# Transposed input from memory, earlier queries of the second head, and four of sixteen expert rows per tile summed on VectorE

## What was changed

The input comes a second time, transposed by the host (`x_turned`), with the weights of `a` and `b` laid out by channel tile. TensorE no longer transposes in the opening: VectorE multiplies the columns by the gain, TensorE starts on them without the norm's scale of each token, and that scale is put on later: TensorE spreads it over the partitions (`spread`), and VectorE multiplies the first three channel tiles' results by it (`scale_values`, `scale_gates`) and the columns themselves for all later products (`norm_columns`, copied back by `normed_back`). The rows of `x` are still loaded, after the columns.

The first head's query of the fourth tile takes the 32 stream tokens with it (`asked_with`), and a later head's queries are four pieces of 272 columns in place of two of 512 and one of 2 x 32; those of the second head stand two by two ahead of the first and the second group of virtual tile 2, where there was one ahead of each of three groups.

In virtual tiles 4 to 31 the last four of the sixteen rows are weighed and summed by VectorE, straight onto the token rows, behind the first group and the first selection of the next tile; ScalarE makes no diagonals for them and TensorE does not multiply them.

```diff
--- before
+++ after
-PROJ = 6
+PIECES = 4
+RAW = [(S_A, 0), (S_A, 1), (S_B, 0)]
+PROJ = PIECES + 3
...
-    order = turn("norm_t", 0) + turn("norm_t", 1) + turn("norm_t", 2) + glu(S_A, (0, 0), (1, 0)) + turn("norm_t", 3)
-    order += turn("norm_t", SAMPLE) + glu(S_A, (0, 1), (1, 1)) + glu(S_B, (0, 0), (0, 1), (1, 0), (1, 1))
+    early = [(c, i) for c in (0, 1) for i in range(2)]
+    order = glu(S_A, *early) + [("spread", 0), ("spread", 1)] + glu(S_B, *early)
     order += glu(S_A, *late) + glu(S_B, *late) + rows(S_Q, 0, 1) + rows(S_V, 0, 1, 2, SAMPLE) + rows(S_K, SAMPLE, 0)
...
-    return order + query(3) + sums(1, 0) + keys(3) + query(4) + sums(1, 1) + keys(4) + sums(1, 2) + sums(1, 3)
+    return order + query(3) + sums(1, 0) + keys(3) + sums(1, 1) + sums(1, 2) + keys(4) + sums(1, 3)
...
+def on_vector(n):
+
+    vt, k = divmod(n, TOPK)
+    return HT <= vt < PH * HT and k >= TOPK - GROUP
+
+
+SUMMED = [sum(not on_vector(m) for m in range(n + 1)) for n in range(VT * TOPK)]
+SUMMED_HERE = [n + 1 - summed for n, summed in enumerate(SUMMED)]
...
-            x_rows(0)
+            def turned_columns(i):
+                sp.dma_start(hT[:, :, i * HALF:(i + 1) * HALF], x_turned[i]).then_inc(s_xt[i], 16)
+
+            def glu_weights(s, first, last, signal):
+
+                cols = slice(first * KD * P, last * KD * P)
+                sp.dma_start(flat(w_ring[:, WEIGHT_ORDER.index(s)])[:, cols], flat(weights[s])[:, cols]).then_inc(signal, 16)
+
+            sp.dma_start(par[:, :], params).then_inc(s_par, 16)
+            turned_columns(0)
+            glu_weights(S_A, 0, 1, s_lead[S_A, 0])
...
+            for t in range(TILES):
+                x_rows(t)
+            glu_weights(S_B, 0, 1, s_lead[S_B, 0])
+            glu_weights(S_B, 1, 2, s_lead[S_B, 1])
             sp.dma_start(u[:, :, PAD + SEQ:PAD + SEQ + PAD], conv_state).then_inc(s_st, 16)
             sp.dma_start(state[:, 1], state_ret).then_inc(s_st, 16)
+            glu_weights(S_A, 2, CT, s_w[0])
+            glu_weights(S_B, 2, CT, s_w[1])
+            weight_rows(S_Q)
             sp.dma_start(cst[:, 0:C_IDENT], consts[:, 0:C_IDENT]).then_inc(s_cst, 16)
...
+                    if FORMER[n] is not None and on_vector(FORMER[n]):
+                        pool.wait_ge(s_here, SUMMED_HERE[FORMER[n]])
+                    elif FORMER[n] is not None:
+                        pool.wait_ge(s_used, SUMMED[FORMER[n]])
...
+            act.wait_ge(s_ident, 16)
+            for t in range(TILES):
+                r = ROWS[t]
+                act.wait_ge(s_rstd, t + 1)
+                nc.scalar.activation(root_diag[0:r, t, 0:r], ident[0:r, 0:r], ACT.Copy, scale=rstd[0:r, t:t + 1])\
+                    .then_inc(s_root, 1)
+
+            def spread(i):
+
+                name = ("spread", i)
+                filled(name)
+                lo, n = (SEQ + PAD, DEC) if i else (0, SEQ)
+                emptied(name, nc.scalar.activation(row_scale[:, lo:lo + n], bank(name)[:, 0:n], ACT.Copy))
 
...
+            def first_tanh():
+                act.wait_ge(s_scaled, 1)
+                nc.scalar.activation(conv[:, 0, :], conv[:, 0, :], ACT.Tanh).then_inc(s_tanh, 1)
+
+            def normed_back():
+
+                for k in range(0, KD, 2):
+                    nc.scalar.activation(hT[:, k:k + 2, :], normedT[:, k:k + 2, :], ACT.Copy).then_inc(s_back, 1)
 
...
-                    if n >= DIAGS:
-                        act.wait_ge(s_used, n - DIAGS + 1)
-                    nc.scalar.activation(diag[:, n % DIAGS, 0:base.shape[-1]], base, ACT.Copy, scale=weight[:, vt % 2, k:k + 1])\
+                    if SUMMED[n] > DIAGS:
+                        act.wait_ge(s_used, SUMMED[n] - DIAGS)
+                    nc.scalar.activation(diag[:, SUMMED[n] % DIAGS, 0:base.shape[-1]], base, ACT.Copy, scale=weight[:, vt % 2, k:k + 1])\
...
+            for i in range(2):
+                dve.wait_ge(s_xt[i], 16)
+                for k in range(KD):
+                    half = hT[:, k, i * HALF:(i + 1) * HALF]
+                    v.tensor_scalar(out=half, in0=half, scalar1=par[:, G_MIX + k:G_MIX + k + 1], scalar2=None,
+                                    op0=ALU.mult).then_inc(s_gained, 1)
...
+            def norm_columns(k):
+                v.tensor_tensor(out=normedT[:, k, 0:SEQ], in0=hT[:, k, 0:SEQ], in1=row_scale[:, 0:SEQ], op=ALU.mult)
+                v.tensor_tensor(out=normedT[:, k, SEQ:T], in0=hT[:, k, SEQ:T], in1=row_scale[:, SEQ + PAD:], op=ALU.mult)                    .then_inc(s_normed, 1)
+
+            for k in range(KD):
+                norm_columns(k)
...
+            def scale_values(c):
+                dve.wait_ge(s_by["act"], EMPTIED[("glu", S_A, c, 1)])
+                v.tensor_tensor(out=u[:, c, PAD:EXT], in0=u[:, c, PAD:EXT], in1=row_scale, op=ALU.mult)
+
+            def scale_gates():
+                dve.wait_ge(s_by["act"], EMPTIED[("glu", S_B, 0, 1)])
+                v.tensor_tensor(out=conv[:, 0, :], in0=conv[:, 0, :], in1=row_scale, op=ALU.mult).then_inc(s_scaled, 1)
 
...
+            scale_values(0)
+            scale_values(1)
+            scale_gates()
+            dve.drain()
...
-            def sum_here(g):
+            def sum_here(vt, g):
 
                 for k in range(g * GROUP, (g + 1) * GROUP):
-                    dve.wait_ge(s_diag, k + 1)
-                    v.scalar_tensor_tensor(out=xs[:, 0], in0=rows_of(k)[:, D:2 * D], scalar=weight[:, 0, k:k + 1],
-                                           in1=xs[:, 0], op0=ALU.mult, op1=ALU.add).then_inc(s_used, 1)
+                    n, part = vt * TOPK + k, xs[:, tile_of(vt)]
+                    dve.wait_ge(s_diag, n + 1)
+                    v.scalar_tensor_tensor(out=part, in0=rows_of(n)[:, D:2 * D], scalar=weight[:, vt % 2, k:k + 1], in1=part,
+                                           op0=ALU.mult, op1=ALU.add).then_inc(s_here if on_vector(n) else s_used, 1)
                     dve.drain()
 
             def add(vt):
...
                 gate_scales(vt)
                 weigh(vt, 0)
                 top_first(vt + 2)
+                if vt > HT:
+                    sum_here(vt - 1, GROUPS - 1)
                 weigh(vt, 1)
                 add(vt - 1)
...
-                w = section(s)
+                if (s, c) in s_lead:
+                    pe.wait_ge(s_lead[s, c], 16)
+                    w = w_ring[:, WEIGHT_ORDER.index(s)]
+                else:
+                    w = section(s)
+                w = flat(w).rearrange("p (c k n) -> p c k n", c=CT, k=KD)
                 out = open_bank(("glu", s, c, i))
+                columns = hT if (s, c) in RAW else normedT
                 for k in range(KD):
-                    last = mm(out[:, 0:HALF], w[:, k, c * P:(c + 1) * P], hT[:, k, i * HALF:(i + 1) * HALF],
-                              start=k == 0, stop=k == KD - 1)
+                    if (s, c) == (S_A, 0):
+                        pe.wait_ge(s_gained, i * KD + k + 1)
+                    elif (s, c, i) == (S_B, 1, 0):
+                        pe.wait_ge(s_normed, k + 1)
+                    last = mm(out[:, 0:HALF], w[:, c, k, :], columns[:, k, i * HALF:(i + 1) * HALF], start=k == 0,
+                              stop=k == KD - 1)
+                done(last)
+
+            def spread(i):
+                out = open_bank(("spread", i))
+                for t in [SAMPLE] if i else range(SAMPLE):
+                    r, lo = ROWS[t], 0 if i else t * P
+                    pe.wait_ge(s_root, t + 1)
+                    last = mm(out[:, lo:lo + r], ones[0:r, :], root_diag[0:r, t, 0:r], start=True, stop=True)
                 done(last)
 
...
-                out = ps[:, Q_BANKS + i, :]
-                if i < 2:
-                    for k in range(KD):
-                        last = mm(out, weights[:, k, i * KEYS:(i + 1) * KEYS], hT[:, k, 0:SEQ], start=k == 0,
-                                  stop=k == KD - 1)
-                else:
-                    for s in range(2):
-                        for k in range(KD):
-                            last = mm(out[:, s * DEC:(s + 1) * DEC], weights[:, k, s * KEYS:(s + 1) * KEYS],
-                                      hT[:, k, SEQ:T], start=k == 0, stop=k == KD - 1)
+                s, half = i // 2, i % 2
+                for k in range(KD):
+                    last = mm(ps[:, Q_BANKS + i, 0:HALF], weights[:, k, s * KEYS:(s + 1) * KEYS],
...
                 for k in parts(vt)[g]:
                     n = vt * TOPK + k
+                    if on_vector(n):
+                        return
                     pe.wait_ge(s_diag, n + 1)
                     if vt >= HT * PH:
...
-                    return {0: lambda: later_query(head + 1, 0), 2: lambda: later_query(head + 1, 1)}
+                    return {g: lambda g=g: later_query(head + 1, g) for g in range(PIECES)}
                 if m == 1:
-                    return {0: lambda: later_query(head + 1, 2), 2: lambda: later_scores(head + 1)}
```

(100 more changed lines are left out.)

115 lines of the change are left out of this document (42 added, 73 removed).

## What the kernel has to compute

```python
h = _rmsnorm(x, norm_mix)
q, k, v, g, a, b = split(h @ w_in)
u = a * sigmoid(b)                       # gated linear unit, channels first in the kernel
c = depthwise_conv(concat(conv_buf, u))  # 31 taps, then a norm over the channels and silu
y = concat(silu(g) * norm(retention(q, k, v)), silu(norm(c))) @ w_out
x = x + y
h = _rmsnorm(x, norm_ffn)
for head in range(8):                    # _peer
    scores = (h @ peer_query)[head] @ sub_keys[head]
    expert, gate = top16_of_the_sums(scores)    # 16 of each half, then 16 of their 256 sums
    act = gelu(dot(h, peer_down[expert]))
    x = x + sum(gate * act * peer_up[expert])
y = _rmsnorm(x, norm_final)
```

## Where the time went without the edit

| | before |
|---|---|
| median of 3 runs | 1678.23 us (1674.15 to 1678.24) |
| profiled execution, its own time | 1672.85 us |
| its span | 1671.1 us |
| PE busy | 1419.8 us (85%) |
| DVE busy | 1178.5 us (71%) |
| ACT busy | 504.4 us (30%) |
| POOL busy | 729.8 us (44%) |
| gathers (q0) | 570.46 MB, 82.5% of the 16 DMA engines' span |
| all DMA | 606.22 MB, mean 363 GB/s |

### Profiler output for the unedited kernel

One profiled execution on the slowest core, in us unless ns is written; L12 is line 12 of the kernel. 1 busy time (PEld: TensorE's weight loads), 2 busy tenths in 40 slices (PEclk: granted clock), 3 DMA queues, 4 the chain that ended last, 5 costly groups with the idle time before them and its releaser, 6 DMA issues.

```text
span 1671.1 us, 14832 instructions
## 1 busy us (share of the span) xinstructions
PE 1419.8 (85%) x4373; PEld 685.7 (41%) x4373; DVE 1178.5 (71%) x2555; ACT 504.4 (30%) x1607; POOL 729.8 (44%) x623
## 2 busy tenths in 40 slices
PE   7999999899798789788987898789878987767843
PEld 6744465555344334333433343334333433322311
DVE  2897858875876777677767776677777777767755
ACT  2111212432333333233333333333333333333332
POOL 1003714454444454454445454444544444454452
PEclk9999999999899999899999998899999999999876
DMA  6202307999999999999999999999999999999997
GB/s 238 101 1 65 143 30 298 365 421 421 421 421 421 421 422 420 421 422 421 406 423 421 420 406 422 421 421 414 420 422 384 413 422 421 421 422 421 422 421 293
DMA packets 85328, 606.22 MB, mean 363 GB/s; under 512 B 11008, under 2 KB 11520, under 8 KB 13568
## 3 DMA queue, kind: packets, MB, share of 16 engines
q0 software_dynamic: 78336, 570.46, 82.5%
q1 hardware_dynamic: 6912, 34.81, 5.6%
HBM read 601.97 MB, written 2.88 MB: 362 GB/s over the span
## 4 chain that ended last, share of the span: by engine, by line
PE 40%; DMA 33%; DVE 14%; issue 4%; DVEq 3%; POOL 3%; ACT 3%; ACTq 0%; POOLq 0%; SPq 0%
DMA arena<-experts,expert 32%; PE ps L1546 25%; PE ps L1504 6%; DVE arena L1201 5%; PE ps L1407 4%; DVE region_b L942 3%; DVEq L1085 3%; POOL arena L550 2%; PE ps L1395 2%; PE ps L1476 1%; ACT weight L788 1%; PE ps L1384 1%; ACT late L799 1%; DVE cst L1181 0%; DVE cst L1178 0%
## 5 line engine op out<-in xcount | busy, mean ns | idle before, releaser
L1546 PE MATMUL ps<-arena,late 128*128 128x512 f32 x2016 | 960.9, 634 | 179.0 <-ACT late L799 178.8
L550 POOL DMA_INDIRECT arena<-experts,expert x544 | 659.6, 1212 | 724.3 <-PE ps L1546 599.2
L1201 DVE CUSTOM_DVE_ANT_0 arena<-arena,hn 128x1024 f32<-128x1024 f32 x544 | 655.1, 1223 | 357.8 <-DMA arena<-experts,expert 351.1
L1546 PEld LDWEIGHTS ps<-arena,late 128*128 128x128 f32 x2016 | 400.9, 203 | 721.7 <-issue 560.0
L785 ACT ACTIVATE gl<-dots 128x4 f32<-128x4 f32 (+1 forms) x139 | 28.5, 205 | 800.9 <-DVE dots L1201 800.8
L799 ACT ACTIVATE late<-cst,weight 128x128 f32<-128x128 f32 (+1 forms) x536 | 169.1, 385 | 9.7 <-issue 0.3
L788 ACT ACTIVATE weight<-gl,gate 128x1 f32<-128x1 f32 x544 | 116.0, 283 | 9.5
L1407 PE MATMUL ps<-arena,hT 128*128 128x512 f32 x256 | 111.7, 595 | 0.0
L1504 PE MATMUL ps<-hT,region_b 128*128 128x512 f32 x224 | 98.4, 592 | 0.0
L942 DVE SCALAR_TENSOR_TENSOR region_b<-region_b,par 128x574 f32<-128x574 f32 x120 | 92.5, 813 | 4.9 <-issue 0.4
L1407 PEld LDWEIGHTS ps<-arena,hT 128*128 128x128 f32 x256 | 48.6, 192 | 58.5 <-issue 58.4
(11 more groups left out here) (156 smaller groups left out, 863.4 us busy)
## 6 DMA issues: line engine op xcount, KB each, us to landing
arena<-weights SPq DMA_DIRECT2D x8, 2048.0 KB, 11.6
region_b<-head_weights SPq DMA_DIRECT2D x8, 1152.0 KB, 9.5
arena<-experts,expert POOLq DMA_INDIRECT x544
xs<-x_prompt SPq DMA_DIRECT2D x4, 512.0 KB, 5.6
y_prompt<-xs SPq DMA_DIRECT2D x4, 512.0 KB, 4.3
cst<-consts SPq DMA_DIRECT2D x1, 836.0 KB, 21.7
hn<-gain_ffn SPq DMA_DIRECT2D x1, 512.0 KB, 3.9
region_b<-gain_ffn SPq DMA_DIRECT2D x1, 512.0 KB, 3.7
```

Of the source, the lines that this page charges most:

```text
L550: pool.indirect_dma_start(rows_of(n), None, experts, bass.IndirectOffsetOnAxis(ap=expert[:, vt % BUFS, k:k + 1], axis=0))\
L1201: last = v.tensor_tensor_reduce(out=rows_of(n)[:, 0:D], in0=rows_of(n)[:, 0:D], in1=hn[:, tile_of(vt)], scale=1.0, scalar=0.0, op0=ALU.mul ...
L1546: last = mm(ps[:, 2 * (vt % 2) + half, :], diag[:, n % DIAGS, :], rows_of(n)[:, D + half * SEC:D + (half + 1) * SEC], start=k == first * G ...
```

## A guess before measuring

Bounds: an opening where VectorE's taps wait for TensorE's projections, then a stream with the DMA at 421 to 422 GB/s. Gains 6 + 5 + 1 = 12 us gave 1666 us, 8 times in 10 between 1655 and 1679.

## On the chip

Run time stayed within half a per cent, down by 0.25%.

The changed kernel takes 1672.1 us (median of 7 runs, 1671.12 to 1673.05); the kernel before, timed beside it, 1675.12 us (7 runs, 1674.15 to 1678.24). The ratio is 0.9975, 95% interval 0.9964 to 0.9986: faster, by 3 to 4 us and not by 12.

What follows compares the result with a forecast made beforehand.

Steps and rivals of the forecast that it cites:

- the opening: Start of the kernel, where VectorE's taps wait for TensorE's projections: taps start near 42 us instead of 48.32, 6 us gained.
- the dips in the DMA rate at the turns of the heads: Stream, where TensorE was late: such dips add up to about 8 us, of which 5 were expected back.
- shorter query products: Stream: the shorter queries were expected to give 1 us.
- the DMA fell to 387 and 275 GB/s, 4.3 us lost: Turn of a head, 1280 to 1300 us: TensorE busy throughout, a gather issued after waiting 8.14 us, rate loss counted as time.
- The first product: Opening: with columns from memory, TensorE's first product was put near 8 us, where its first projection had started at 14.87.
- I take the 6 us as kept: Between taps and ring start: next stages hang on the taps' end and TensorE is earlier too, so all 6 us stay.
- VectorE's room for four more sums in a tile: Stream: VectorE is busy 28.0 of a tile's 40 us; four rows at 1.28 us add 5.1 us and still fit.
- TensorE's relief: Stream: TensorE loses 5 us of work a tile.
- The strongest way to the other side: Stream: four slots freed some 10 us later, ring dry 1.5 us in 28 tiles, 42 us added, 1714 us; slower 0.11.
- close but fits: Ring of 12 slots at 2.5 us a row gives about 27 us, against 22 counted until the first slot is free.

## Looking back

### Why the prediction was wrong in size

Forecast were 12 us: 6 from the opening, 5 from the dips in the DMA rate at the turns of the heads, 1 from shorter query products. The ratio measured is 0.9975 (0.9964 to 0.9986), 3 to 4 us. The sign was right, and the gain is about what the new opening alone gave at the start of the stream (3.4 us). The forecast of 1666 us was also counted from a median of three runs, 1678.23 us; timed beside the changed kernel the kernel before took 1675.12 us, so 3 us of the distance to the measured 1672.1 us lie in the base.

**The main cause: the rows of the stream come at the pace of the slowest of the 16 DMA engines, and that engine did not wait for TensorE.** In the kernel before, the last of a gather's sixteen semaphore increments came 4.3 us behind the fifteenth (median), and up to 7 us. With all sums of the stream back on TensorE and the rest as changed, the kernel took 1670.96 us, ratio 0.9972 (0.9961 to 0.9983), the same as with the vector sums within the intervals. The 189 us of TensorE's work that the vector sums take away (1390.5 us busy against 1201.8) bought no time.

**The step that failed: "the DMA fell to 387 and 275 GB/s, 4.3 us lost".** The forecast took the missing rate at the turns of the heads as lost time and expected 5 us of it back once TensorE was relieved. The rate in the profile is a mean of 16 engines. Within that very dip the rows landed 2.50 us apart in the kernel before, as anywhere else: at 1291.45 us fifteen of the sixteen parts of a row were there and those engines ran dry, while the last part came at 1298.46 us and its engine still had work. The change did remove the dip, to 423 and 419 GB/s, as forecast, and the 5 us did not follow: with the vector sums alone the kernel before became 3 us slower. Over 109 rows early in the stream, a kernel with 0.4 us of mean idle time and one with 4.2 us had their rows 9.3 and 10.1 us late; with the vector sums put earlier, 0.5 us of idle time went with 10.4 us.

**The opening: right in kind, 6 us forecast, 4.8 us at the convolution's taps, 3.4 us at the first dot product of the stream.** These are differences of two executions. Over all profiled kernels the stream began at 257.8, 258.3 and 259.8 us with the old opening, and at 253.8 to 255.3 us in four with the new one. The first product was put near 8 us and came at 8.62. The sum left out the 1.4 us of copy, product and first instruction between TensorE's last early product and the taps. Another 1.2 us went when TensorE met twelve transposes at a lower clock: 2.74 us in place of 1.53, as the chains of both kernels show.

```profile
199.51 1.53 PE ps L1384 x12
```

```profile
194.47 2.74 PE ps L1472 x12
```

The stretches ahead of these products and with them, first before, then after (us, then PE, PEld, DVE, ACT and POOL busy, the granted clock, DMA share, GB/s):

```profile
195.00:199.00 4.00, 1.47 (x56) 1.20 (x44) 3.91 (x7) 1.60 (x2) 3.49 (x4) 1.00 0.01 2
199.00:202.00 3.00, 2.49 (x15) 1.94 (x16) 3.00 (x3) 3.00 (x10) 2.81 (x2) 1.00 0.11 40
```

```profile
190.00:194.00 4.00, 0.20 (x8) 0.00 (x0) 3.91 (x7) 1.64 (x2) 3.49 (x4) 1.00 0.01 2
194.00:197.00 3.00, 2.53 (x12) 2.53 (x13) 3.00 (x3) 2.71 (x9) 2.80 (x2) 0.60 0.08 31
```

From 194 to 197 us the granted clock was 0.60 of full speed on average, partly at the lower level of 1.2 GHz, after four microseconds with TensorE busy for 0.20 us; before, it was 1.00 from 199 to 202 us, after four with 1.47 us. So "I take the 6 us as kept" was too much as well.

**VectorE's room for four more sums in a tile: right.** It was busy for 28.0 of a tile's 40 us before and for 33.2 after, with sums of 1.281 us each. TensorE's relief was put at 5 us a tile and was 6.7 us, 189 us over 28 tiles; as it was not what the rows waited for, the difference did not matter.

**The strongest way to the other side: half right.** The forecast's rival was that the slots which VectorE frees come too late and the ring runs dry in each tile, 1.5 us each. They do come late: GpSimd waited for these sums 28 times, 336 us in all, and the mean rate lost 8.5 us more than before. Most of that was slack of the faster engines: these ended the stream 6.3 us ahead of the slowest before and 0.7 us ahead of it after, and the stream itself was 2.8 us longer, a tenth of a microsecond a tile. The vector sums by themselves, put into the kernel before, made it slower by a ratio of 1.0019 (1.0010 to 1.0028), 3 us; on the changed opening their cost is not resolved (1672.1 us with them and 1670.96 us without, with intervals that overlap), and 3 us is not excluded there. Put one group of dot products later, they cost 212 us, 7.6 us a tile, in the one run made, so the margin that the forecast called "close but fits" was as narrow as it said.

**What stays open.** By which waits the vector sums cost 3 us in the kernel before, where the rows came 2.9 us later in all; how much of the gain belongs to the queries; and what makes the slowest engine slow. 3000 more instructions, 0.20 MB of loads, pushed the rows up to 7.07 us late in the middle of the stream, and only 1.1 us of it was left in the time, so such loads do hold up the rows, though not through one engine alone.

### What to carry to other kernels

When a stream of transfers is the bound, take its pace from the landings of the transfers (the starts of the instructions that waited for them), not from the mean rate: a dip in the mean costs nothing as long as the landings keep their distance. Taking work off an engine pays only if the landings wait for slots that this engine frees; here 189 us of TensorE's work were moved and nothing came back. Where idle engines lower the mean, ask whether the slowest one is idle too; the spread of a transfer's semaphore increments shows it. Free a ring's slots with room to spare: 10 us later than the place chosen here was the difference between a loss of about 3 us at most and one of 212 us.

### What the hardware showed that was not expected

- One DMA engine of 16 ends several microseconds behind the rest: after about 1654 us the kernel before still moved 25 to 29 GB/s, one sixteenth of 422, until about 1660, and fifteen increments of the last row's semaphore were there at 1654.79 us, the sixteenth at 1661.11. The Trainium skill's page "DMA: Bandwidth & Descriptors", section "Latency and other measured facts", says that two of the engines are usually slower than the others in traces; this profile shows one behind, and does not tell which.
- Delays of different DMA engines do not add up. 0.20 MB of added instruction loads made the rows 7.07 us late, most of it within about 75 us, and six later delays of 0.95 us each, present in the kernel before, no longer showed.
